# A weight ring of twelve slots filled four at a time, in place of fourteen filled two at a time

### Which function is being tuned?

```python
def _mixer(x, ...):
    z = x @ w_in + b_in                      # 2048 columns of GLU, 2048 q, 256 k, 256 v, two gates of 2048
    ...
    u = silu(layer_norm(depthwise_conv31(ga * sigmoid(gb))))
    y_conv = u @ w_conv_out
    y_attn = sliding_window_attention(q, k, v, sinks)
    m = sigmoid(gate_a) * y_conv + sigmoid(gate_b) * y_attn
    return m @ w_mix_out

def _peer_chunk(xc, ...):
    q = (xc @ w_peer_q).reshape(C, 8, 2, 128)
    ...                                       # top 16 of each half, then the best 16 sums: eidx, gates g
    u = expert_u[eidx]
    h = einsum('cd,ced->ce', xc, u)
    a = gelu(h) * g
    return einsum('ce,ced->cd', a, expert_v[eidx])

x = layer_norm(ALPHA * x + _mixer(x));  x = layer_norm(ALPHA * x + _peer(x))
```

### What does the change do?

A weight load now covers four slots, so that one row for each partition is 32 KB, and it waits until all four slots that it overwrites have been used; TensorE waits for the whole load before it reads the first of its four slots. There are 27 weight loads in place of 54. The ring has 12 slots in place of 14, since 12 can be divided by four; the gathers use the same ring, one slot each as before. The weights in HBM are laid out anew, with the same gap of 64 elements behind each row.

```diff
-RING = 14
-PITCH = 2 * SLOT + 64
+RING = 12
+LOAD = 4
+PITCH = LOAD * SLOT + 64
...
-        ring_pairs = [fixed(f"ring{2 * i}", [P, 2 * SLOT]) for i in range(RING // 2)]
-        ring = [ring_pairs[i // 2][:, SLOT * (i % 2):SLOT * (i % 2) + SLOT] for i in range(RING)]
+        ring_loads = [fixed(f"ring{LOAD * i}", [P, LOAD * SLOT]) for i in range(RING // LOAD)]
+        ring = [ring_loads[i // LOAD][:, SLOT * (i % LOAD):SLOT * (i % LOAD) + SLOT] for i in range(RING)]
...
-                return landed[n % RING // 2], 16 * (n // RING) + 16
+                return landed[n % RING // LOAD], 16 * (n // RING) + 16
...
-            def load(pair):
-                n = 2 * pair
+            def load(i):
+                n = LOAD * i
                 if n >= RING:
-                    sp.wait_ge(*freed(n + 1))
-                sp.dma_start(ring_pairs[pair % (RING // 2)][:, :], weights[pair, :, 0:2 * SLOT])\
-                    .then_inc(landed[pair % (RING // 2)], 16)
+                    sp.wait_ge(*freed(n + LOAD - 1))
+                sp.dma_start(ring_loads[i % (RING // LOAD)][:, :], weights[i, :, 0:LOAD * SLOT])\
+                    .then_inc(landed[i % (RING // LOAD)], 16)
...
-            for pair in range(2, N_W // 2):
-                load(pair)
+            for i in range(2, N_W // LOAD):
+                load(i)
```

More of the change, by code:

```diff
@@ L276, in sem @@
             return ctx.enter_context(nc.semaphore(name))
-        landed = [sem(f"landed{i}") for i in range(RING // 2)]
+        landed = [sem(f"landed{i}") for i in range(RING // LOAD)]
         gathered = [sem(f"gathered{i}") for i in range(RING)]
@@ L1452 @@
         _slots(a["w_peer_q"][0], 4 * NKEY, 4)])
-    weights = weights.reshape(N_W // 2, 2, P, SLOT).transpose(0, 2, 1, 3).reshape(N_W // 2, P, 2 * SLOT)
-    weights = np.concatenate([weights, np.zeros((N_W // 2, P, PITCH - 2 * SLOT), np.float32)], axis=2)
+    weights = weights.reshape(N_W // LOAD, LOAD, P, SLOT).transpose(0, 2, 1, 3).reshape(N_W // LOAD, P, LOAD * SLOT)
+    weights = np.concatenate([weights, np.zeros((N_W // LOAD, P, PITCH - LOAD * SLOT), np.float32)], axis=2)
     rows = np.zeros((N_ROWS, 2 * B), np.float32)
```

### What does the profiler show before the change?

How to read it: one execution, slowest core, us unless ns; L and a number is a source line. 1 busy time by engine, 2 the same in 40 slices (tenths; PEclk the granted TensorE clock), 3 DMA queues, 4 the chain that set the end, 5 groups by cost and what they waited for, 6 DMA issues and landing times.

```text
span 723.6 us, 6461 instructions; the slowest of 8 cores (716.4 to 723.6 us)
## 1 busy us (share of the span) xinstructions
PE 511.4 (71%) x2508; PEld 220.8 (31%) x2508; DVE 376.2 (52%) x752; ACT 85.0 (12%) x267; POOL 209.6 (29%) x135
## 2 busy tenths in 40 slices
PE   3799999998767677587943036323395878999984
PEld 0122332343212222156623034122241334444321
DVE  0400299321100100219989999999995946583002
ACT  0000010643010010021010013300132011100000
POOL 0000000000000000004384547856788743244500
PEclk9999999999998999878865556555599799989998
DMA  9999999999999999999999999999999999989993
GB/s 269 326 340 344 341 340 346 337 337 346 346 342 341 349 345 342 345 340 339 326 344 340 344 336 326 346 341 340 336 322 342 339 342 322 333 284 289 340 341 144
DMA packets 27444, 238.60 MB, mean 330 GB/s; under 512 B 4667, under 2 KB 4923, under 8 KB 5471
## 3 DMA queue, kind: packets, MB, share of 16 engines
q0 software_dynamic: 18432, 122.10, 49.8%
q1 hardware_dynamic: 8982, 116.09, 47.1%
HBM read 249.78 MB, written 0.52 MB: 346 GB/s over the span
## 4 chain that ended last, share of the span: by engine, by line
DMA 41%; DVE 31%; PE 23%; issue 2%; POOL 2%; ACT 0%; DVEq 0%; SPq 0%; POOLq 0%
DMA ring<-weights 28%; DVE ring L1341 13%; DMA ring<-exp_v,expert_v 9%; PE sc L761 8%; PE z L422 5%; DMA ring<-exp_u,expert 3%; DVE prod L1054 2%; DVE uc L1055 2%; PE z L705 2%; DVE hot_a L1220 2%; DVE claims L1226 2%; PE yps L717 1%; PE z L472 1%; POOL ring L388 1%; PE sc L676 1%
## 5 line engine op out<-in xcount | busy, mean ns | idle before, releaser
L388 POOL DMA_INDIRECT ring<-exp_u,expert x64 | 120.7, 1886 | 281.5 <-DVE expert L1209 207.0
L1341 DVE SCALAR_TENSOR_TENSOR ring<-ring,x 128x2048 f32<-128x2048 f32 x64 | 143.8, 2285 | 10.9 <-DMA ring<-exp_u,expert 10.6
L761 PE MATMUL sc<-ring,spread 128*64 128x512 f32 x512 | 126.8, 639 | 20.6 <-DMA ring<-exp_v,expert_v 20.6
L392 POOL DMA_INDIRECT ring<-exp_v,expert_v x64 | 87.4, 1366 | 71.3 <-PE sc L761 47.0
L422 PE MATMUL z<-ring,xT 128*64 128x512 f32 x384 | 91.7, 615 | 14.9 <-DMA ring<-weights 14.9
L761 PEld LDWEIGHTS sc<-ring,spread 128*64 128x64 f32 x512 | 35.6, 145 | 97.9 <-issue 64.3
L676 PE MATMUL sc<-claims,hot_a 128*128 128x128 f32 x128 | 23.0, 363 | 48.6 <-DVE claims L1226 48.6
L422 PEld LDWEIGHTS z<-ring,xT 128*64 128x64 f32 x384 | 26.5, 141 | 65.9 <-issue 43.8
L705 PE MATMUL z<-table,hot_at 128*128 128x256 f32 x128 | 39.6, 451 | 8.5 <-ACT z L912 8.5
L422 PE MATMUL z<-ring,mT 128*64 128x512 f32 x128 | 34.1, 681 | 15.3 <-DMA ring<-weights 14.6
L717 PE MATMUL yps<-posts,hot_a 128*128 128x64 f32 x128 | 20.1, 331 | 24.6 <-DVE posts L1313 24.6
(11 more groups left out here) (256 smaller groups left out, 556.7 us busy)
## 6 DMA issues: line engine op xcount, KB each, us to landing
ring<-weights SPq DMA_DIRECT2D x54, 2048.0 KB, 37.0
xT<-x_t SPq DMA_DIRECT2D x1, 1152.0 KB, 14.3
ring<-exp_u,expert POOLq DMA_INDIRECT x64, 20.7
ring<-exp_v,expert_v POOLq DMA_INDIRECT x64, 19.3
out<-y SPq DMA_DIRECT2D x2, 256.0 KB, 2.7
xT<-x_t SPq DMA_DIRECT2D x1, 384.0 KB, 3.4
par<-params SPq DMA_DIRECT2D x1, 272.0 KB, 20.4
con<-consts SPq DMA_DIRECT2D x1, 172.0 KB
```

The lines of the kernel that those rows point to most:

```text
L388: pool.indirect_dma_start(ring[n % RING][:, :], None, exp_u, bass.IndirectOffsetOnAxis(ap=expert[:, unit, k:k + 1], axis=0)).then_inc(gath ...
L392: pool.indirect_dma_start(ring[n % RING][:, :], None, exp_v, bass.IndirectOffsetOnAxis(ap=expert_v[:, unit, k:k + 1], axis=0), bounds_chec ...
L761: m = pe.matmul(sc[T * e:T * e + T, b, :], spread[:, unit, k, :], w[:, c:c + B], start=False, stop=last)
L1341: dve.scalar_tensor_tensor(out=row, in0=row, scalar=1.0, in1=x2[:].rearrange("p c f -> p (c f)"), op0=ALU.mult, op1=ALU.mult, accum_out=hi ...
```

### How fast was the old version?

| what | before |
|---|---|
| median time | 723.27 us |
| the profiled execution's own time | 725.45 us |
| its span (slowest core, core 1) | 723.6 us |
| spans of the 8 cores | 716.4 to 723.6 us |
| TensorE busy | 511.4 us (71%) |
| VectorE busy | 376.2 us (52%) |
| GpSimd busy | 209.6 us (29%) |
| DMA, mean over the span | 330 GB/s |
| HBM read, over the span | 346 GB/s |
| share of the chain that ended last | DMA 41%, VectorE 31%, TensorE 23% |
| a weight load (2048 KB), issue to landing | 37.0 us (median of 54) |
| a gather of expert_u / of expert_v, issue to landing | 20.7 / 19.3 us (median of 64 each) |

### What happened to the run time?

Change in run time: +2.9%.

| | before | after |
|---|---|---|
| median time | 723.06 us (4 runs, 721.35 to 724.11) | 744.11 us (4 runs, 742.34 to 744.37) |
| ratio | 1 | 1.0288 (95% interval 1.0262 to 1.0314) |
| the profiled execution's own time, its span | 725.45, 723.6 us | 742.34, 740.5 us |
| spans of the 8 cores | 716.4 to 723.6 us | 734.4 to 740.5 us |
| weight load, issue to landing | 37.0 us (2 MB) | 26.5 us (4 MB) |

The kernel is 21 us slower by the medians of the times, and 16.9 us slower between the two profiled executions (742.34 against 725.45 us).

The account below looks back on a forecast made before the run. The kernel was taken to be bound by its transfers, the DMA engines being full through the weights and nearly all of the expert part. The sum was 723.3 + 5 + 6 + 2 = 736 us, with 726 to 746 as the range.

Parts of the forecast that it names:

- Longer rows bring no rate: Weight loads and gathers: 8 KB and 16 KB rows need the same engine time per byte, so longer rows promise little.
- the 4% that longer rows might have brought: Weight transfers, strongest way to the other side: 4% over 340 us returns 13 us; faster by over 0.5% had chance 0.06.
- The engines run dry beside the key/value stage: Key/value stage: slots 28 to 31 may be requested only after its end near 103.5 us; +5 us, inherited by the rest.
- the idling before: Key/value stage: from slot 27's landing near 100.6 us to the stage's end near 103.5, engines idle some 3 us.
- At the layer norm four slots cost TensorE 5 us: Layer norm after the mixer: the coarser load delays TensorE some 5 us, but queued loads and gathers should cover it.
- A term put at nothing: Layer norm after the mixer: TensorE's delay of some 5 us, taken as covered, adds nothing to the forecast sum.
- VectorE's pauses with 12 slots: Between key/value stage and final gathers: pauses for choosing experts are covered by 12 slots rather than 14, +2 us.
- Two gathers more behind the last stop: End, after the ring full of expert_v rows waits for coefficients: two slots less mean two more gathers, +6 us.
- both terms: Shorter ring: +2 us for VectorE's pauses while choosing experts and +6 us for two more gathers at the end.
- the smaller term: VectorE's pauses for choosing experts, covered by 12 slots rather than 14: +2 us.

### Why was the prediction right on the side and short on the size?

736 us was forecast, with 726 to 746 as the range; 744.1 was measured, slower by 21 us and not 13. The main cause of the measured outcome is the ring: it is filled in pieces of four slots, and it holds two slots fewer. The two cost about the same. Up to the start of the second look-up the coarse loads cost 9.6 us (515.4 to 525.0, median of the cores): the DMA engines run dry beside the key/value stage, and the mixer's last load comes as one piece. Behind it the two missing slots cost the gathers 8.0 us (194.8 to 202.8 us until the last gather is read). With loads of two and only the ring shortened, the first part was 0.9 us and the second 9.4; with the coarse loads kept and the gathers back in 14 slots, the first part stayed (10.8 us) and the cores' spans fell from 738.0 to 730.4 us.

The two parts add up to 17.6 us, and the profiled executions are 16.9 us apart. The other 4 us between these and the 21 us of the medians are the scatter of the executions: the profiled one of the kernel before took 2.4 us more than the median, that of the changed kernel 1.8 us less.

Point by point:

- *Longer rows bring no rate.* Right. The weights' engine time went from 340.8 to 339.9 us, and the 4% that longer rows might have brought, 13 us, did not come. From 200 to 300 us the changed kernel moved 346 GB/s against 343 before, but run again it moved 343 as well, as did the kernels with 16 KB rows and 12 slots. The kernel before reads 346 GB/s of HBM over its span; the Trainium skill, "DMA: Bandwidth & Descriptors", section "Where 436 GB/s comes from", puts one core's share of the HBM at about 358 GB/s and names the HBM side as what binds a transfer between HBM and SBUF. The traces agree: the rates stay 3 to 4% under that share with either row.
- *The engines run dry beside the key/value stage: +5 us, 3 of idling and 2 for the new load to start.* Right in its mechanism, short in its size: 8.7 us of transfers lost, the mixer's last load read 7.1 us later. The end of the stage was forecast at 103.5 and came at 103.3 us, and the new load started some 2 us behind it. The term that was mis-sized is the idling before, 3 us forecast and about 7 measured: it hangs on the moment at which slot 27 lands, the last one that the ring has room for. That was counted in whole slots of 3.08 us from the landing of the last GLU pair at 63.7 us and came out at 100.6, but at that moment the transfers behind the pair were already part way. (1.049 MB at 343 GB/s is 3.06 us, which moves it by only 0.2 us.) Bytes would have told: the kernel before moved 324 GB/s over its first 90 us, which is 29.2 MB, and slot 27 ends at 31.6 MB, which is 97 us at 343 GB/s. The changed kernel was there at about 96 us: from 95 to 100 us the DMA share of its core 1 is 0.26, and from 100 to 105 us 0.00.
- *At the layer norm four slots cost TensorE 5 us, covered by queued loads and gathers.* The 5 us were right (4.7), the cover was only partial. The chain from the layer norm through the choice of experts runs on TensorE and VectorE and waits for gathers only at its end, where core 1 had 2.8 us to give. Splitting that one load moved the layer norm by 5.4 us, the second look-up by 2.9 and the last gather by 2.0 us on the same four cores. A term put at nothing was so worth some 2 to 3 us.
- *VectorE's pauses with 12 slots: +2 us.* Wrong in its place: from the choice of the third group of experts to the second look-up it is 133.3 us both times. There VectorE works without a break, and 12 slots still feed it. What was lost instead lay one stage on, from the second look-up to the third: 65.9 us before, 69.1 with 12 slots alone, 66.8 and 66.2 with the gathers in 14 (its cores 2 and 3).
- *Two gathers more behind the last stop: +6 us.* From the third look-up to the last gather it is 129.3 us before, 134.5 after and 134.6 with 12 slots alone, so 5.2 us. Together with the stage ahead of it the shorter ring cost 8.0 to 9.4 us against 8 for both terms. The sum held, partly by luck, since the smaller term was argued for a stage that lost nothing.
- *Not thought of: the hole is not the same on each core.* The DMA shares of 0.65 to 0.80 spread the mixer's last load over 6.3 us (300.0 to 306.4), the core with the highest share first and the one with the lowest last; before, it lay within 1.1 us (296.4 to 297.5). At the end this is not seen: the spans lie within 6.1 us after and 7.2 us before.

### What carries over to other kernels?

When a ring is made coarser, take each stage in which the consumer is slower than the transfers, add up the bytes in the ring at its start, and compare the time at which they have landed with the time at which the next request may go out. Count in bytes and not in landings, since a landing hides how far the next transfers are. And look for the last load ahead of each barrier: what it brings in one piece is work that stands on the path, and what is queued behind it may cover only a part (here the layer norm moved by 5.4 us and the last gather by 2.0).

### What did the runs show of the hardware?

In the key/value stage a low clock cost the kernel before no transfers, and the changed kernel nearly twice the hole. Core 7 of the kernel before:

```profile
90.00:120.00 30.00, 29.02 (x104) 9.08 (x105) 26.89 (x20) 2.71 (x6) 0.00 (x0) 0.81 0.99 334
```

Core 0 of the changed kernel with 14 slots for the gathers, where it had that clock too:

```profile
90.00:120.00 30.00, 29.02 (x99) 8.96 (x101) 22.12 (x18) 2.71 (x6) 0.00 (x0) 0.81 0.46 167
```

The ring of 14 had the slack for it (DMA share 0.99, the core's span 719.6 us); with loads of four the hole grows from 8.7 to 30 x 0.54 = 16 us, and the mixer's last load is read at 313.6 us. The changed kernel itself, run again, shows the same on its cores 0 and 1 (clock 0.81, DMA share 0.42 and 0.45, that load read at 316.0 and 313.6 us). This holds for this stage alone: in another execution of the kernel before, cores with a mean clock of 0.81 and 0.82 took 733.1 and 735.7 us.

The Trainium skill, "TensorE: Matmul & The Clock Gate", section "Seeing it yourself", tells of a limiter that takes a whole die to 13/16 of the clock, 0.81. The value agrees with the rows. The extent does not: here pairs of cores had it while the other pair of the same die was granted 1.00 in the same stretch (cores 6 and 7, with 4 and 5 at 1.00, in the kernel before), and the measurement decides. What starts it here was not tried.
